# GpSimd's subtractions in pieces of 320 elements, and C's operands split one map at a time with duplicates written by ScalarE

**Trace summary.** How to read it: one execution, slowest core, us unless ns; L and a number is a source line. 1 busy time by engine, 2 the same in 40 slices (tenths; PEclk the granted TensorE clock), 3 DMA queues, 4 the chain that set the end, 5 groups by cost and what they waited for, 6 DMA issues and landing times. The chain is left out here.

```text
span 1472.5 us, 18418 instructions
## 1 busy us (share of the span) xinstructions
PE 1351.9 (92%) x6872; PEld 1142.4 (78%) x6872; DVE 774.4 (53%) x1761; ACT 624.9 (42%) x1250; POOL 482.7 (33%) x193
## 2 busy tenths in 40 slices
PE   6899899999978899999998989999999779999995
PEld 5777787888866697888887777788887568888884
DVE  5556747553256655332374674774423765633145
ACT  4355344444244445533244543444534444644232
POOL 3332242232431224234443323333234122433443
PEclk9899999999998999999999999999999999999998
DMA  6322142132321123332413223323224111422221
GB/s 247 88 79 65 53 112 70 47 86 58 97 72 42 31 76 96 95 101 77 138 37 100 58 58 97 90 54 81 61 72 108 48 36 29 126 72 83 83 86 57
DMA packets 146840, 116.44 MB, mean 79 GB/s; under 512 B 5440, under 2 KB 131776, under 8 KB 146496
## 3 DMA queue, kind: packets, MB, share of 16 engines
q1 hardware_dynamic: 146608, 114.22, 27.1%
q10 hardware_dynamic: 144, 1.05, 0.2%
HBM read 112.10 MB, written 3.15 MB: 78 GB/s over the span
## 5 line engine op out<-in xcount | busy, mean ns | idle before, releaser
L649 POOL TENSOR_TENSOR weights_rest<-raw_weights,weights_head 128x1280 fp32r<-128x1280 f32 (+4 forms) x178 | 459.3, 2582 | 929.9 <-ACT weights_head L926 929.9
L664 PE MATMUL product<-weights_head,stationary_head 128*128 128x512 f32 (+3 forms) x768 | 294.6, 384 | 4.0 <-issue 4.0
L665 PE MATMUL product<-weights_rest,stationary_head 128*128 128x512 f32 (+3 forms) x768 | 288.2, 375 | 0.0
L926 ACT ACTIVATE weights_head<-raw_weights 128x1280 fp32r<-128x1280 f32 (+4 forms) x178 | 198.0, 1114 | 212.6 <-PE product L666 163.0
L666 PE MATMUL product<-weights_head,stationary_rest 128*128 128x512 f32 (+3 forms) x768 | 288.0, 375 | 0.0
L664 PE MATMUL product<-stationary_head,weights_head 128*128 128x512 f32 x640 | 265.4, 415 | 0.0
L666 PE MATMUL product<-stationary_head,weights_rest 128*128 128x512 f32 x640 | 254.7, 398 | 0.0
L665 PE MATMUL product<-stationary_rest,weights_head 128*128 128x512 f32 x640 | 254.2, 397 | 0.0
L1032 ACT ACTIVATE probabilities<-probabilities,negated_maxima 128x256 f32<-128x256 f32 (+3 forms) x160 | 86.6, 541 | 232.7 <-DVE negated_maxima L1316 232.5
L664 PEld LDWEIGHTS product<-weights_head,stationary_head 128*128 128x128 f32 x768 | 147.9, 193 | 25.6 <-issue 5.0
L666 PEld LDWEIGHTS product<-weights_head,stationary_rest 128*128 128x128 f32 x768 | 147.1, 192 | 24.3
(11 more groups left out here) (203 smaller groups left out, 1838.6 us busy)
## 6 DMA issues: line engine op xcount, KB each, us to landing
raw_weights<-in_w_in_dram SPq DMA_DIRECT2D x104, 512.0 KB, 3.8
raw_weights<-in_w_in_dram SPq DMA_DIRECT2D x72, 256.0 KB, 3.0
raw_weights<-in_w_branch_dram SPq DMA_DIRECT2D x80, 128.0 KB, 3.9
raw_weights<-in_w_out_dram SPq DMA_DIRECT2D x16, 512.0 KB, 3.6
merged<-in_w_mem_kv_dram SPq DMA_DIRECT2D x4, 1024.0 KB, 8.9
raw_weights<-in_w_in_dram SPq DMA_DIRECT2D x8, 416.0 KB, 3.2
raw_weights<-in_w_in_dram SPq DMA_DIRECT2D x8, 296.0 KB, 4.1
residual<-in_x_dram SPq DMA_DIRECT2D x4, 512.0 KB, 12.4
```

Source lines behind the costliest of these rows:

```text
L649: nc.gpsimd.tensor_tensor(WL[:, sw, 0:n], RAW[:, sr, 0:n], WH[:, sw, 0:n].bitcast(F32), ALU.subtract).then_inc(lo_done.sem, lo_done.step(i ...
L664: nc.tensor.matmul(dst, sh, mh, start=start, stop=False)
L665: nc.tensor.matmul(dst, sh, ml, start=False, stop=False)
L926: return nc.scalar.activation(dst, src, ACT.Copy, scale=scale)
```

**Old kernel.**

| | before |
|---|---|
| time, median of 3 (lowest to highest) | 1473.98 us (1470.32 to 1475.21) |
| time of the profiled execution; its span | 1474.56 us; 1472.5 us |
| mean granted clock of PE | 0.971 |
| PE busy | 1351.9 us, 92% |
| DVE, ACT, POOL busy | 774.4 us (53%), 624.9 us (42%), 482.7 us (33%) |
| PE's scores (L875) waiting for DVE's mask (L1316), whole run | 53.4 us in 25 waits, longest 6.9 us |
| POOL's subtraction of 1280 elements a partition (L649) | 82 times, mean 2945 ns |
| POOL's subtraction of 512 elements a partition (L649) | 8 times, mean 1287 ns |

**Computes.**

```python
def hybrid_layer(h, ...):
    pr = split_projection(h @ w_in)
    o_a = dsa_attention(aq, ak, av, iq, ik, pr['i_w'])      # top-k sparse, with an index branch
    o_b = moba_attention(bq, bk, bv)
    o_c = rms_norm(diff_attention(cq, ck, cv, lam), diff_norm) * (1.0 - lam_init)
    o_d = mla_attention(qn, qr, kn, kr, dv)
    o_e = memory_attention(eq, mk, mv)
    y = stack([o_a, o_b, o_c, o_d, o_e]) * silu(z)
    out = sum(sigmoid(g) * einsum('btnc,ncd->btnd', y, w_branch)) @ w_out
    return layer_norm(DN_ALPHA * x + out, ln_g, ln_b)

def diff_attention(q, k, v, lam):                            # q, k: 4 heads x 2 maps x 32
    s = einsum('bqhcd,bkhcd->bhcqk', q, k) * 32 ** -0.5       # per map c (k has the map index too)
    p = softmax(where(causal, s, -inf))
    return einsum('bhqk,bkhd->bqhd', p[:, :, 0] - lam * p[:, :, 1], v)
```

**Patch.** POOL's subtraction of a weight unit is cut into pieces of 320 elements, with one signal after the last. C's `ev` step works on one map instead of one head: ACT writes the second copy of the query head and of the key head itself, which DVE did with two casts, and the steps of heads 1 to 3 stand later, one map at a time. For A and B, ACT writes the duplicate of the key head in place of DVE. Some stages begin or end a few groups later.

```diff
 def diff_steps():
-    out = [[x] for j in range(2) for x in prep_steps("C", j)] + [[], []]
+    out = [[("qt", "C", 0)], [("ev", "C", 0, 0)], [("ev", "C", 0, 1)], [], []]
     for i in range(UNITS + 3):
...
-        if i in (4, 8):
-            third += prep_steps("C", 1 + i // 4)
+        if i == 4:
+            third.append(("qt", "C", 1))
+        j, m = divmod(i + 3, 4)
+        if j < NH and m < 2 and i < UNITS:
+            third.append(("ev", "C", j, m))
         out += [first, second, third]
...
 PLACES = [
-    ("index transposes", ("E", 0, 0), ("E", 1, 3), 0.0),
+    ("index transposes", ("E", 0, 2), ("E", 2, 1), 0.0),
-    ("index scores", ("E", 2, 0), ("A0", 1, 3), 0.0),
-    ("top of tile 1", ("A1", 0, 3), ("A0", 2, 0), 0.0),
-    ("top of tile 2", ("A0", 2, 1), ("B1", 3, 3), 0.0),
+    ("index scores", ("E", 2, 2), ("A0", 2, 1), 0.0),
+    ("top of tile 1", ("A1", 1, 1), ("A0", 2, 1), 0.0),
+    ("top of tile 2", ("A0", 2, 2), ("B1", 3, 3), 0.0),
-    ("B attention", ("gE0", 0, 4), ("gE1", 3, 3), 0.0),
+    ("B attention", ("gE0", 1, 0), ("gE1", 3, 3), 0.0),
...
+PIECE = 320
...
 # POOL
-                        nc.gpsimd.tensor_tensor(WL[:, sw, 0:n], RAW[:, sr, 0:n], WH[:, sw, 0:n].bitcast(F32),
-                                                ALU.subtract).then_inc(lo_done.sem, lo_done.step(item))
+                        for at in range(0, n, PIECE):
+                            part = slice(at, min(at + PIECE, n))
+                            ins = nc.gpsimd.tensor_tensor(WL[:, sw, part], RAW[:, sr, part], WH[:, sw, part].bitcast(F32),
+                                                          ALU.subtract)
+                        ins.then_inc(lo_done.sem, lo_done.step(item))
...
 # ACT, "ev" of C
-                            for m in range(2):
-                                r = slice(at + 32 * m, at + 32 * m + 32)
-                                slot = 4 * (j % 2) + 2 * m
-                                copy(TL[0:32, slot, :], qs[r, :]).then_inc(moved.sem, moved.step(("evq", b, j, m)))
-                                copy(TL[0:32, slot + 1, :], ks[r, :]).then_inc(moved.sem, moved.step(("evk", b, j, m)))
+                            m = step[3]
+                            r = slice(at + 32 * m, at + 32 * m + 32)
+                            slot = 4 * (j % 2) + 2 * m
+                            copy(TL[64:96, slot, :], qs[r, :])
+                            copy(TL[0:32, slot, :], qs[r, :]).then_inc(moved.sem, moved.step(("evq", b, j, m)))
+                            copy(TL[32:64, slot + 1, :], ks[r, :])
+                            copy(TL[0:32, slot + 1, :], ks[r, :]).then_inc(moved.sem, moved.step(("evk", b, j, m)))
...
 # ACT, "ev" of A and B
+                                copy(TL[o, 2 * (j % 2) + 1, :], ks[r, :])
                                 copy(TL[r, 2 * (j % 2) + 1, :], ks[r, :]).then_inc(moved.sem, moved.step(("evk", b, j)))
...
 # DVE, "ev" of C
-                            for m in range(2):
+                            for m in step[3:]:
...
                                 go(nc.vector.tensor_tensor(TL[32:64, slot, :], qs[r, :], TL[0:32, slot, :].bitcast(F32), ALU.subtract))
-                                go(nc.vector.tensor_copy(TL[64:96, slot, :], TL[0:32, slot, :].bitcast(F32)))
                                 dve.wait_ge(moved.sem, moved.at(L, ("evk", b, j, m)))
-                                go(nc.vector.tensor_copy(TL[32:64, slot + 1, :], TL[0:32, slot + 1, :].bitcast(F32)))
                                 ins = nc.vector.tensor_tensor(TL[64:96, slot + 1, :], ks[r, :], TL[0:32, slot + 1, :].bitcast(F32),
                                                               ALU.subtract)
...
 # DVE, "ev" of A and B
-                                go(nc.vector.tensor_copy(TL[o, slot + 1, :], TL[r, slot + 1, :].bitcast(F32)))
```

More of the change, by code:

```diff
@@ L834, in _ @@
                         last.then_inc(t_done.sem, t_done.step(("q", b, e)))
-                        done = (rest, L, ("ev", b, e if b == "D" else 2 * e + 1))
+                        done = (rest, L, {"C": ("ev", b, 2 * e + 1, 1), "D": ("ev", b, e)}.get(b, ("ev", b, 2 * e + 1)))
                         freed[name] = done
@@ L857, in _ @@
                         if t == 0:
-                            pe.wait_ge(rest.sem, rest.at(L, ("ev", b, j)))
+                            pe.wait_ge(rest.sem, rest.at(L, ("ev", b, j, 1) if b == "C" else ("ev", b, j)))
                             if b == "E" and u == 0:
@@ L996, in _ @@
                     elif kind == "ev":
-                        _, b, j = step
+                        b, j = step[1:3]
                         qs, ks, at = prep_source(b, j)
@@ L1015, in _ @@
                         else:
-                            r, _ = rows(j)
+                            r, o = rows(j)
                             copy(TL[r, 4 + j if b == "E" else 2 * (j % 2), :], qs[r, :]).then_inc(moved.sem, moved.step(("evq", b, j)))
@@ L1247, in _ @@
                                 go(nc.vector.tensor_tensor(TL[32:64, slot, :], qs[r, :], TL[0:32, slot, :].bitcast(F32), ALU.subtract))
-                                go(nc.vector.tensor_copy(TL[64:96, slot, :], TL[0:32, slot, :].bitcast(F32)))
                                 dve.wait_ge(moved.sem, moved.at(L, ("evk", b, j, m)))
-                                go(nc.vector.tensor_copy(TL[32:64, slot + 1, :], TL[0:32, slot + 1, :].bitcast(F32)))
                                 ins = nc.vector.tensor_tensor(TL[64:96, slot + 1, :], ks[r, :], TL[0:32, slot + 1, :].bitcast(F32),
                                                               ALU.subtract)
-                                if m == 0:
-                                    go(ins)
                         elif b == "D":
```

**After the run.** The kernel now needs 3.1% less time.

The changed kernel takes 1427.82 us (median of four, 1427.58 to 1428.06), the one before 1473.2 us beside it: a ratio of 0.9693, with a 95% interval of 0.9676 to 0.971, or 45.4 us. The profiled execution's span is 1425.9 us, 46.6 us under the 1472.5 us of before.

A forecast was written before the change was run, and what follows sets the result against it. TensorE, busy 92% of the span, sets the end: 26 us of waits, about 10 of clock and 4 from shorter holds make 40 us off 1474, so 1434 us, between 1416 and 1455.

The forecast's parts named there:

- C's bursts of operand work: C's attention, three bursts per layer: TensorE waits for the mask; spreading them gives 26 us of waits and 10 of clock.
- shorter holds of DVE by POOL: DVE line L1372 in C's attention: quarter pieces hold DVE at most about 0.8 us, gaining 4 of 25.0 us.
- six waits of 4.29 us: C's attention, both layers: TensorE's waits for the mask go, 26 us of 47.7 us of idle time.
- 10 us of clock: C's two stretches: near half of up to 22.5 us lost to TensorE's slow clock comes back with the bursts.
- one or two groups of products would cover a map's operands: C's steps: 2.17 us of ACT and two DVE operations per step, covered by one or two product groups.
- off the path: ACT's 48 copies of about 0.55 us were claimed not to delay TensorE.
- The strongest way to no gain: C's per-map steps: 12 stalls of 2.1 us per layer cost the 50 us of before; time 1476 us.

The follow-up runs named there:

- the split alone: Kernel before with C's operands one map at a time and ACT writing the duplicates (A and B too), POOL's subtractions whole, stages at old places: 1456.57 us, ratio 0.9888.
- whole heads again: Changed kernel with both maps of a head in one step at the old places, duplicates still by ACT, POOL in pieces: 1443.08 us, ratio 0.9781.

**Why the forecast of 40 us less came close, though its two terms did not.**

The forecast was 1434 us and the time 1427.8. It said that C's bursts of operand work (ACT's copies and DVE's operations for a whole head's queries and keys, all in one step) would give 36 us, 26 of waits and 10 of clock, and shorter holds of DVE by POOL 4. The first came out at about half and the second at six times its size; that the sum came close is luck, as the two errors cancel.

**The main cause is POOL's pieces.** A subtraction of a weight in one instruction, about 2.9 us, held DVE until its end; cut into pieces of 320 elements and with nothing else changed, the kernel takes 25.5 us less (1448.0 against 1473.5 us), and with the subtractions whole again the changed kernel loses 28.3 us. Pieces of 640 stand between (1439.8 us). The interval of the 25.5 us, 18 to 30, overlaps that of the split alone, 12 to 21, so it takes both directions to call the pieces the larger part (28.3 us came back without them, 15.3 with whole heads again); the changed kernel with the whole split taken back was not run. The longest hold by a weight's subtraction fell from 2.76 to 0.73 us. 77 of the 78 held DVE instructions of before end, but for the time that they take by themselves, within 0.4 us of the end of a POOL instruction (68 of a weight's subtraction, 9 of an addition on the residual), and they are operations with two inputs in SBUF or copies within SBUF. The Trainium skill states this in SBUF — State Buffer, section "Who interferes with whom": a VectorE instruction with two inputs in SBUF contends with a GpSimd instruction that reads SBUF, copies and casts can contend too, and the pair of ports that they share is an exclusive lock. The trace agrees: 2.13 us for 36 elements beside a running subtraction, 0.18 us without one.

**The step that failed: the size of the two terms.** The forecast looked for the holds' cost only in the 25.0 us of one DVE line inside C's attention and counted 4 us. It ignored that holds anywhere on DVE can delay TensorE. With the pieces alone the traced execution was 3.0 us shorter in the two gate stages beside C's attention, but 5.1 in the projection stage E, 8.9 in the B stages, 8.0 in the gate stages gE0 and gE1 and 6.0 in the D stages. Of the 46.6 us by which the changed kernel's span fell, 26.4 lie outside C's stretches. A list of every DVE line whose mean is far over its shortest time would have shown it before: 124.1 us were held in 78 instructions, and only 27 us of that in that line and the casts of C's operands. Even inside C the piece changed less than one line tells: that line fell from 25.0 to 9.4 us, but the line behind it rose from 5.1 to 12.0, since each following operation can be held by the next piece.

**The bursts: right in kind, too large.** The forecast took six waits of 4.29 us as gone and 10 us of clock as given back. C's stretches lost 15.9 us of idle time and 4.3 us otherwise, 20.2 us, and with the split alone the whole kernel lost 17.0 us. That a burst costs stands: with whole heads together again, but the two casts per map still gone from DVE, 15.3 us came back, most of it in gA0, the first of the two gate stages beside C's attention. ACT's copies are twice as many in such a burst as before (16 in 9.70 us in the first, against 8 in 4.36), so what the spreading would bring without the duplicates on ACT stays open. The waits were sized well: before, the three bursts of a layer cost 6.79, 3.33 and 4.29 us of waiting in layer 0 and nearly the same in layer 1, 29 us in all. What failed is the step that one or two groups of products would cover a map's operands. They cover the second map of a head (waits of 0.8 us at most), but the first map of heads 1, 2 and 3 still costs 3.26, 4.86 and 3.13 us in layer 0, 22.5 us in both layers. The timeline of the changed kernel at the second of these waits:

```profile
439.91 1.28 ACT L933 ACTIVATE weights_head<-raw_weights 128x1280 fp32r<-128x1280 f32 x1 [0.38 <-PE branch_product L673]
441.21 2.39 ACT L933 ACTIVATE score_operands<-product 32x512 fp32r<-32x512 f32 x4
...
442.43 0.68 DVE L1257 TENSOR_TENSOR score_operands<-product,score_operands 32x512 fp32r<-32x512 f32 x1 [1.08 <-ACT score_operands L933]
443.64 0.68 DVE L1259 TENSOR_TENSOR score_operands<-product,score_operands 32x512 fp32r<-32x512 f32 x1 [0.53 <-ACT score_operands L933]
444.43 0.18 DVE L1344 RECIPROCAL reciprocals<-row_sums 128x4 f32<-128x4 f32 x1
...
446.56 0.55 DVE L1321 CUSTOM_DVE_ANT_0 probabilities<-scores,consts_sb 128x384 f32<-128x384 f32 x1
...
447.17 0.69 PE L882 MATMUL scores<-score_operands 96*128 96x384 f32 x1 [4.86 <-DVE negated_maxima L1321]
447.66 0.63 PE L671 MATMUL product<-stationary_head,weights_head 128*128 128x512 f32 x1
```

ACT first makes a weight's head (1.28 us), then the four copies (2.39 us); DVE waits for them twice, and then a finished head's six operations (444.43 to 446.56) stand before the mask. So ACT's copies, called off the path in the forecast, are on it here: two of these four are the duplicates.

**What the moved stages did was left out of the forecast's sum.** Alone they gave nothing (1476.5 us, 0.24% slower): the projection stage E became 10.3 us shorter and the A stages 10.0 us longer. Put on top of the split they changed nothing either (1456.13 against 1456.57 us). The two parts alone make 42.5 us of the 45.4. The other 2.9 us are less than the intervals of the two; whether they come from the moves in the company of the pieces stays open, as both parts without the moves was not run.

**The strongest way to no gain** that the forecast named was 12 waits of 2.1 us in a layer, from ACT's copies standing twice as often between the scores. Waits of that kind came, but as three larger ones in a layer, 11.3 us, and not as one for each map or more.

**What to carry to other kernels.**

Where GpSimd and VectorE work at once, look for VectorE instructions whose mean is far above their shortest time, over the whole kernel and not only in the stage at hand: of 124 us of such holds, cutting GpSimd's subtractions in four took 42 away here, and 25.5 us of time. Cut them as long as their engine has idle time: POOL's busy time rose from 482.7 to 569.6 us, and what TensorE waits for the rests at the start of the two layers stayed the same (3.6 us in all, 4.0 before). The additions on the residual, which were not cut, still hold DVE for up to 2.18 us. Spread a burst of small work over several steps of the bottleneck's stream, and look at what else stands in the in-order queues at each new place, as that decides whether the spread piece is covered.

**What the runs showed of the hardware that was not expected.**

- Between two pieces DVE gets one operation in, and the next is held again: in 3.03 us of POOL's pieces four DVE operations of 0.87, 0.72, 0.91 and 0.40 us passed, where 0.18 to 0.23 us is usual. So a cut in four lowered the longest hold by a weight's subtraction from 2.76 to 0.73 us but the sum of all holds only from 124.1 to 84.7, with 135 held instructions in place of 78.
- POOL's pieces are not a quarter of the whole: 908 ns for 320 elements beside 2945 for 1280, 1596 for 640, and 375 for the last 64 of a subtraction of 1024.
